# Rounded sample products, split history values, and ones on TensorE at the start of a streaming trunk

### Which function is being tuned?

```python
xn = rms_norm(x, g_mix_pre)
q, k, v, o, ig, fg, glu, xq, gates = split(xn @ w_in)        # D_MODEL 1024, 4 heads x 256
# branch A: mLSTM, per head, b = cumsum(log_sigmoid(f))
d = where(causal, b[j] - b[s] + ig[s], -inf);  a = b + m
m_row = maximum(a, max(d))
s = (q @ k.T) * exp(d - m_row)
num = exp(a - m_row) * (q @ c.T) + s @ v                     # c: carried state, or history
den = exp(a - m_row) * (q @ n) + sum(s)
h = num / maximum(abs(den), exp(-m_row))
c_new = w_old * c + einsum(w_s, v, k)                        # n_new, m_new likewise
y_ml = head_rms_norm(h) * g * sigmoid(o)
# branch B: u = ga * sigmoid(gb); y_cv = silu(layer_norm(causal_dwconv(u, width 31)))
# branch C: y_xa = softmax(xq @ mem_k.T / 16) @ mem_v, memory of 256 tokens
mixed = sum(sigmoid(gate_b) * (y_b @ w_branch_b))
x = x + rms_norm(mixed @ w_out)
x = x + rms_norm((silu(fa) * fb) @ w_ffn_out)                # fa, fb = rms_norm(x) @ w_ffn_in
```

### What does the change do?

TensorE multiplies a matrix of ones with itself 16 times before it waits for anything but the ones. The first two token chunks and the first weight unit are loaded as halves of four k each, and their scaling and products go by halves. Weight units are split one unit further ahead, and the reduction of a chunk comes before the low half. The scores of the history wait for the low half of q k by k. The history values of a head are three rounded products of the halves of U and of the value weights, and the next head's own values go ahead of them. In the sample part, scores, keys and values are stacked at rows 0, 32 and 64 so that one rounded product over 80 rows gives the three terms; these products and the update come later in the order of units. The first 42 convolution taps move to the GLU stage, and the state of the convolution is loaded earlier.

```diff
...
 V_MIX, V_MEM, V_POST, V_FFN, V_FPOST, V_CB, V_HEAD, V_LG, V_LB = range(9)
 NV = 9
 RAW = 11
+STACK = 64 + TS
+SA, SB, SC = (slice(b, b + TS) for b in (0, 32, 64))
 
 
...
         v1 = sb("v1", [P, H, E1], F32, s_h2)
-        kwl = sb("kwl", [P, H, DH], F32, s_h2)
+        s_h2.enter_context(nc.sbuf_tensor("key_gap", [P, H, DH], F32))
         g_th = sb("g_th", [P, 2, NOWN], F32, s_h2)
         rms, l_total = sb("rms", [P, 2, NOWN], F32, s_h2), sb("l_total", [P, NOWN], F32, s_h2)
         s_h2.close()
...
+        s_st = ExitStack()
+        k_st = sb("k_st", [STACK, H, DH], F32R, s_st)
+        v_st = sb("v_st", [STACK, H, E1 + 1], F32R, s_st)
+        s_stk = sb("s_stk", [STACK, H, TS], F32R, s_st)
+        s_st.close()
         q_lo = sb("q_lo", [P, KT, H, P], F32R)
 
 
...
+        def by_head(unit):
+
+            return unit.rearrange("p k c -> p (k c)").rearrange("p (k c) -> p k c", k=KT // 2)
+
+        def value_high(h):
+
+            return vw_hi_b[:, (h - 1) % 2] if h else vw_hi_a
 
         def out_tile(n, width):
 
...
                 sp.dma_start(x_in[:, j % X_RING, :, 0:n], src).then_inc(x_loaded[j % X_RING], 16)
 
             sp.dma_start(cols[:], a["vectors"]).then_inc(vec_loaded, 16)
-            load_x(0)
-            load_x(1)
-            load_w(0)
+            halves = (slice(0, KT // 2), slice(KT // 2, KT))
+            for b, ks in enumerate(halves):
+                for j in range(2):
+                    sp.dma_start(x_in[:, j, ks, 0:P], a["x_chunks"][j][:, ks]).then_inc(x_loaded[j] if b else first_half[j], 16)
+                sp.dma_start(raw(0)[:, ks], a["weights"][0].rearrange("p (k c) -> p k c", k=KT)[:, ks]).then_inc(w_loaded[0] if b else first_half[2], 16)
...
 
-                wait_loaded(pe, u)
+                if u:
+                    wait_loaded(pe, u)
+                else:
+                    pe.wait_ge(first_half[2], 16)
                 out_free(u)
                 if u >= SPLIT:
                     pe.wait_ge(m_lowered, 2)
                     pe.wait_ge(w_lowered, u - SPLIT + 1)
                 for k in range(KT):
                     if u == 0:
+                        if k == KT // 2:
+                            wait_loaded(pe, u)
                         pe.wait_ge(mem_scl[0], k + 1)
                         pe.wait_ge(mem_scl[1], k + 1)
                     if u < SPLIT:
...
                     pe.wait_ge(*((n_scl, j - 3) if j > 3 else (s_done, 1)))
                 nc.tensor.matmul(PS[:, 4 + j % 2, 0:n], ones[0:n], diag[0:n, j % 2, 0:n], start=True, stop=True).then_inc(n_bc, 1)
 
+            pe.wait_ge(ones_set, 1)
+            for _ in range(16):
+                nc.tensor.matmul(PS[:, 7, 0:P], ones[:], ones[:], start=True, stop=True)
             pe.wait_ge(ready, 3)
             for u in range(Q0):
 
...
             def hist_scores(t):
 
                 if t == 0:
-                    pe.wait_ge(q_low, KT)
                     wait_evicted(pe, out_no(WK0 - 1))
                 if t > 1:
                     pe.wait_ge(p_done, t - 1)
                 pe.wait_ge(x_low, t + 1)
                 for k in range(KT):
+                    if t == 0:
+                        pe.wait_ge(q_low, k + 1)
                     for i, (x, q) in enumerate(((x_hi, q_hi), (x_hi, q_lo), (x_lo, q_hi))):
                         last = nc.tensor.matmul(PS[:, t % 2, :], x[:, t % 2, k], q[:, k].rearrange("p h c -> p (h c)"),
...
                     pe.wait_ge(p_sum, HT)
+                    pe.wait_ge(u_low, KT)
                 if h > 1:
                     pe.wait_ge(inter_read, h - 1)
                 for k in range(KT):
-                    last = nc.tensor.matmul(PS[:, 2 + h % 2, 0:DH], U_X[:, k, h], head_tile(h, k), start=k == 0, stop=k == KT - 1)
...
+                    w_hi, w_lo = value_high(h)[:, k], by_head(w_low[:, raw_slot(V0 + 2 * h + k // 4)])[:, k % 4]
+                    for i, (u, w) in enumerate(((U_hi, w_hi), (U_lo, w_hi), (U_hi, w_lo))):
+                        last = nc.tensor.matmul(PS[:, 2 + h % 2, 0:DH], u[:, k, h], w, start=k == 0 and i == 0, stop=k == KT - 1 and i == 2)
                     if k % 4 == 3:
                         last.then_inc(w_used, 1)
...
             for k in range(KT):
                 hist_rows(k)
+            head_values(0)
             for h in range(H):
-                head_values(h)
+                if h + 1 < H:
+                    head_values(h + 1)
                 if h == 1:
                     decays(0)
...
                 if t or hp:
                     pe.wait_ge(at_num, 2 * t + hp)
+                if t:
+                    pe.wait_ge(s_top, 3)
                 for i in range(2):
                     h = 2 * hp + i
-                    last = nc.tensor.matmul(PS[0:n, 2 + i, 0:E1], (sT, sT_s)[t][0:n, h, 0:n], v1[0:n, h], start=True, stop=True)
+                    last = nc.tensor.matmul(PS[0:n, 2 + i, 0:E1 + t], s_stk[:, h] if t else sT[:, h], v_st[:, h] if t else v1[:, h], start=True, stop=True)
                 last.then_inc(at_intra, 1)
                 if t == 0:
                     return
                 pe.wait_ge(at_kw, 1)
+                pe.wait_ge(k_low, 1)
                 pe.wait_ge(state_loaded, 16)
                 for i in range(2):
                     h = 2 * hp + i
...
 
-                n = TS
                 pe.wait_ge(at_num, 4)
...
                     pe.wait_ge(at_C, 1)
                 for i in range(4):
                     h, z = 2 * hp + i // 2, i % 2
-                    last = nc.tensor.matmul(PS[:, 4 + i, 0:E1], kwl[0:n, h, P * z:P * (z + 1)], v1[0:n, h], start=True, stop=True)
+                    last = nc.tensor.matmul(PS[:, 4 + i, 0:E1 + 1], k_st[:, h, P * z:P * (z + 1)], v_st[:, h], start=True, stop=True)
                 last.then_inc(at_U, 1)
 
             def xa_scores(t):
...
             beside = {0: [(scores, 0), (scores, 1), (row_mean, 1)], 1: [(turns, 0)], 2: [(attend, 0, 0)], 3: [(attend, 0, 1), (row_mean, 2)],
-                      6: [(turns, 1)], 7: [(attend, 1, 0)], 8: [(attend, 1, 1)], 10: [(update, 0)],
-                      12: [(xa_scores, 0), (update, 1)], 15: [(xa_turn, 0)], 16: [(xa_scores, 1)], 17: [(xa_sum, 0, range(0, 4))], 18: [(xa_sum, 0, range(4, KT))],
+                      6: [(turns, 1)], 9: [(attend, 1, 0)], 10: [(attend, 1, 1)],
+                      12: [(xa_scores, 0), (update, 0)], 13: [(update, 1)], 15: [(xa_turn, 0)], 16: [(xa_scores, 1)], 17: [(xa_sum, 0, range(0, 4))], 18: [(xa_sum, 0, range(4, KT))],
                       20: [(xa_turn, 1)], 22: [(xa_sum, 1, range(0, 2))], 23: [(xa_sum, 1, range(2, 4))], 24: [(xa_sum, 1, range(4, 6))],
...
             act.wait_ge(vec_loaded, 16)
-            act.wait_ge(x_loaded[1], 16)
+            act.wait_ge(first_half[1], 16)
             for k in range(KT):
+                if k == KT // 2:
+                    act.wait_ge(x_loaded[1], 16)
                 nc.scalar.activation(A_mem[:, k, P:2 * P], x_in[:, 1, k], ACT.Copy, scale=cols[:, V_MEM, k:k + 1]).then_inc(mem_scl[1], 1)
+            act.wait_ge(first_half[0], 16)
             squares(0)
...
-            weight_high(SPLIT)
-            weight_high(SPLIT + 1)
+            for u in range(SPLIT, SPLIT + 3):
+                weight_high(u)
...
                     squares(j)
-                weight_high(u + SPLIT + 2)
+                weight_high(u + SPLIT + 3)
...
+
+                if h == 0:
+                    act.wait_ge(sx_done, HT)
+                if h == 1:
+                    act.wait_ge(w_used, V0)
+                if h == 3:
+                    act.wait_ge(inter_done, 2)
+                for b in range(2):
+                    wait_loaded(act, V0 + 2 * h + b)
+                    nc.scalar.copy(value_high(h)[:, 4 * b:4 * b + 4], by_head(raw(V0 + 2 * h + b))).then_inc(vw_high, 1)
+
             for k in range(KT):
                 if k < KT - 1:
                     act.wait_ge(u_done, k + 1)
                 else:
                     act.wait_ge(w_used, V0)
-                nc.scalar.activation(U_X[:, k].rearrange("p h c -> p (h c)"), PS[:, 2 + k % 2, :], ACT.Copy, scale=cols[:, V_MIX, k:k + 1]).then_inc(u_read, 1)
+                nc.scalar.activation(U_hi[:, k].rearrange("p h c -> p (h c)"), PS[:, 2 + k % 2, :], ACT.Copy, scale=cols[:, V_MIX, k:k + 1]).then_inc(u_read, 1)
+                if k == 3:
+                    value_split(0)
...
                 last.then_inc(de_exp, 1)
 
+            value_split(1)
+            value_split(2)
             keep_inter(0)
+            decay_exp()
             keep_inter(1)
-            decay_exp()
+            value_split(3)
...
 
             def weigh_keys():
+                act.wait_ge(st_zero, 5)
                 act.wait_ge(at_kT, 1)
                 for h in range(H):
-                    last = nc.scalar.activation(kwl[0:TS, h], PS[0:TS, 4 + h // 2, DH * (h % 2):DH * (h % 2 + 1)], ACT.Copy,
```

(139 more changed lines are left out.)

10 lines of the change are left out of this document (7 added, 3 removed).

### What did one profiled run look like?

One profiled execution on the slowest core, in us unless ns is written; L12 is line 12 of the kernel. 1 busy time (PEld: TensorE's weight loads), 2 busy tenths in 40 slices (PEclk: granted clock), 3 DMA queues, 4 the chain that ended last, 5 costly groups with the idle time before them and its releaser, 6 DMA issues.

```text
span 615.6 us, 10388 instructions; the slowest of 8 cores (614.6 to 615.6 us)
## 1 busy us (share of the span) xinstructions
PE 594.5 (97%) x4272; PEld 558.5 (91%) x4272; DVE 283.1 (46%) x748; ACT 140.3 (23%) x299; POOL 18.7 (3%) x44
## 2 busy tenths in 40 slices
PE   3999999999899999999999999999999999999995
PEld 3988999999888888899888899999999999999994
DVE  4577125599767989445753231211114622232003
ACT  5452221242333221101256310000022300001000
POOL 3000000000000000000000000000001000000000
PEclk9999999999999999999999999999999999999998
DMA  8985999178395000184884556688988778988821
GB/s 248 321 276 164 304 298 286 29 232 273 98 116 128 1 0 2 42 267 137 266 281 144 172 186 197 223 277 275 294 270 265 249 265 270 269 276 270 268 90 38
DMA packets 39183, 124.17 MB, mean 202 GB/s; under 512 B 9272, under 2 KB 9912, under 8 KB 38624
## 3 DMA queue, kind: packets, MB, share of 16 engines
q1 hardware_dynamic: 39136, 123.51, 65.9%
HBM read 121.21 MB, written 2.28 MB: 201 GB/s over the span
## 4 chain that ended last, share of the span: by engine, by line
PE 89%; DVE 4%; DMA 3%; ACT 2%; issue 1%; SPq 1%; DVEq 0%; ACTq 0%
PE PS L533 48%; PE PS L948 7%; PE PS L670 6%; PE PS L684 6%; PE PS L566 3%; PE PS L718 3%; PE PS L622 2%; PE PS L653 2%; PE PS L730 2%; DMA w_raw<-in_weights 2%; PE PS L701 2%; PE PS L855 1%; PE PS L879 1%; DMA x_in<-in_x_chunks 1%; SPq L440 1%
## 5 line engine op out<-in xcount | busy, mean ns | idle before, releaser
L533 PE MATMUL PS<-A_own,w_raw 128*128 128x144 f32 (+1 forms) x1152 | 156.0, 293 | 0.0
L533 PEld LDWEIGHTS PS<-A_own,w_raw 128*128 128x128 f32 x1152 | 150.4, 190 | 1.7 <-issue 1.5
L533 PE MATMUL PS<-f_op,w_raw 128*128 128x144 f32 x704 | 87.0, 286 | 0.0
L533 PEld LDWEIGHTS PS<-f_op,w_raw 128*128 128x128 f32 x704 | 86.5, 190 | 0.4 <-issue 0.2
L1551 DVE SCALAR_TENSOR_TENSOR c_out<-ext,taps,c_out 128x174 f32<-128x174 f32 x240 | 76.7, 390 | 0.0
L1750 DVE SCALAR_TENSOR_TENSOR ga<-g_th,PS 128x144 f32<-128x144 f32 x24 | 7.3, 305 | 81.1 <-PE PS L533 81.1
L948 PE MATMUL PS<-G_op,w_raw 128*128 128x144 f32 x352 | 43.3, 286 | 0.0
L948 PEld LDWEIGHTS PS<-G_op,w_raw 128*128 128x128 f32 x352 | 43.2, 190 | 0.0
L1769 DVE TENSOR_SCALAR y_o<-PS,cols 128x144 f32<-128x144 f32 x16 | 5.9, 368 | 50.8 <-ACT l_sq L1224 50.8
L1207 ACT ACTIVATE g_th<-PS 128x144 f32<-128x144 f32 x24 | 7.0, 290 | 92.1 <-PE PS L533 92.1
L670 PE MATMUL PS<-q_hi,x_hi 128*128 128x512 f32 x56 | 22.7, 406 | 1.6 <-DVE q_lo L1573 1.6
(11 more groups left out here) (292 smaller groups left out, 874.0 us busy)
## 6 DMA issues: line engine op xcount, KB each, us to landing
w_raw<-in_weights SPq DMA_DIRECT2D x202, 512.0 KB, 5.3
w_raw<-in_x_rows SPq DMA_DIRECT2D x8, 512.0 KB, 5.4
A_hist<-in_x_chunks SPq DMA_DIRECT2D x7, 512.0 KB, 11.0
x_in<-in_x_chunks SPq DMA_DIRECT2D x3, 512.0 KB, 5.5
C_S<-in_state_c SPq DMA_DIRECT2D x1, 1028.0 KB, 9.5
out_state_s<-C_S SPq DMA_DIRECT2D x1, 1028.0 KB, 8.9
cache_kT<-in_cache_k SPq DMA_DIRECT2D x1, 1024.0 KB, 12.7
cache_v<-in_cache_v SPq DMA_DIRECT2D x1, 1024.0 KB, 10.5
```

The source lines that it names most:

```text
L533: last = nc.tensor.matmul(out_tile(out_no(u), width), raw(u)[:, k], moving(k), start=k == 0, stop=k == KT - 1)
```

### How long did it take before?

| | before |
|---|---|
| median of 3 runs | 618.13 us |
| runs | 618.05, 618.13, 639.54 us |
| profiled execution | 617.36 us, span 615.6 us |
| spans of the 8 cores | 614.6 to 615.6 us |
| TensorE matmul busy | 594.5 us (97%) |
| VectorE busy | 283.1 us (46%) |
| ScalarE busy | 140.3 us (23%) |
| DMA | 124.17 MB, mean 202 GB/s |
| chain that ended last | PE 89%, DVE 4%, DMA 3%, ACT 2% |

### Faster or slower?

New time over old: 1.0107, so slower.

The changed kernel is slower. Against the kernel before on the same chip the ratio is 1.0107, with a 95% interval of 1.0078 to 1.0136. The run that counts for the changed kernel took 624.99 us, and one more execution on record 624.98 us; the kernel before took 618.05 to 618.93 us.

A forecast was written before the change was run, and what follows sets the result against it. TensorE was taken to bound the kernel wherever the change acts, except at the start. Savings of 1.0 + 1.5 + 2.1 + 4.4 = 9.0 us took 618.1 to 609.1 us; predicted 609.0 us, range 605.5 to 613.0.

The forecast's parts named there:

- The terms of the sum: Whole kernel: savings of 1.0 at the start, 1.5 in history scores, 2.1 in history values and 4.4 us in the sample.
- the weight transfer: At the start: TensorE's chain runs through 13.33 us of weight loading, landing at 30.65 us, so little of its lead stays.
- moving convolution taps to the GLU stage only gives VectorE room: VectorE loses convolution taps to the GLU stage, so splits of weights and U were expected just in time; no price given.
- That a stop costs only its own length: Not stated outright: the sum has no term for slower products after TensorE idles; only the opposing case has them.
- its way to the other side: Late splits of values, keys and scores idle TensorE, next products run at 313 ns; ends at 620 us, no separate chance.
- The start: Opening products: ones and half loads bring TensorE about 3.5 us ahead; 1.0 us kept, for the earlier splits.
- The wait of the history scores for all of `q_lo`: History scores: the 1.6 us wait becomes one per k with only the last k late, saving 1.5 us.
- The history values as rounded products: Each of four heads: 8 fp32 products at 3.45 us become 24 rounded ones at 2.93 us, saving 2.1 us in all.
- The sample as rounded products over 80 rows: Sample part: scores pairs 0.97 to 0.24 us twice, update groups 1.93 to 0.48 us twice, saving 4.4 us.
- Two more units of time: Sample part: the operands of the rounded products get two more units in which to be ready; no separate size.

### Why was the prediction wrong?

Forecast were 609.0 us, 1.5% faster, in a range of 605.5 to 613.0; measured were 624.99 us and a ratio of 1.0107, slower by 1%. (The terms of the sum give 609.1, and the weight transfer that it reads as landing at 30.65 us landed at 30.60; nothing hangs on either.)

- **The step that failed: that moving convolution taps to the GLU stage only gives VectorE room.** The prediction counted only what the other stages win by the move and gave the move itself no price. In that stage (39.5 us, of which VectorE was busy 10.5) VectorE does little, but one short thing of it is awaited: the reduction of a token chunk, 1.4 us long, which TensorE needs at the end of the unit in hand. The seven taps (2.2 us) were queued in front of it, in two of the six places at the moment when TensorE needed it, after a product that comes only when a unit is finished. In the kernel before this reduction ended just as TensorE reached it (79.65 and 79.71 us), so nearly all of the taps' time became a stop: TensorE stood idle 2.0 us twice. **This is the main cause.** Only this move, put into the kernel before, made it 5.6 us slower (624.52 against 618.9 us, one run; the mean span of the cores rose from 615.6 to 621.2 us); taking only this out of the changed kernel, by putting the taps behind the reductions, turned 1.0107 into 0.9971 (mean span 618.4 to 612.4 us). The GLU stage shows it directly: 39.5 us before, 43.8 to 45.95 us changed, 39.5 us with the taps behind.
- **That a stop costs only its own length.** Behind these stops of 2 us the granted clock fell to 0.50 for some 3.4 us, on seven of the eight cores, and cost 1.7 us more (a GLU stage of 45.5 against 43.8 us on the core that was spared). The prediction had this only as its way to the other side, and set it at places where operands are late in the value and sample stages. Filling the idle time with products of ones kept the clock at 1.00 on all cores in this stage and left the delay of 4.3 us (a stage of 43.8 us): with only the taps moved into the kernel before, the loss was 0.6% with the filling (ratio 1.0060, interval 1.0039 to 1.0082) and 0.9% without, the second from one run. The slowest core sets the time, and the stretches do not fall on all cores alike: in the profiled execution core 1, the slowest of the six that were not slowed, had three (mean clock 0.985) and a late start, core 2, the fastest, had one (0.993). The spans went from 614.6-615.6 us to 614.8-623.2 us.
- **The start, forecast 1.0 us better, was about 1.5 us worse.** The prediction had TensorE come about 3.5 us ahead by the products of ones and the halved loads, and lose most of it at the mean of the third token chunk. That was right: on core 2 the first 32 entries ended at 15.8 instead of 19.3 us, and TensorE waits 2.4 us at that mean, which comes at 35.4 us as before (35.6). But the first GLU unit began at 64.4 us in the mean of the cores, 62.9 before, since six of eight cores run on at half clock behind that wait, and cores 1 and 4 come to it late (the mean at 37.8 and 38.3 us; before, no core was later than 36.4). Leaving the products of ones out of the changed kernel did not change it (64.5 us). Whether the halved loads make cores 1 and 4 late was not tried.
- **The wait of the history scores for all of `q_lo`, the low half of the turned queries, forecast 1.5 us: right.** The wait of 1.6 us is gone and the stages up to the scores are 1.6 us shorter.
- **The history values as rounded products, forecast 2.1 us: 1.5 us.** The products cost what was said (2.94 us a head against 3.45, with 3.05 once); 0.7 us came back as a wait, since the first head's `v_T` stands behind nine taps and the low half of U.
- **The sample as rounded products over 80 rows, forecast 4.4 us: 1.0 us.** The products did shrink by 3.6 us, twice 0.57 and twice 1.21 (a pair costs 0.40 us and an update group 0.72, not 0.24 and 0.48). But TensorE then waited 1.9 us for `num`, 0.7 us for the state and 0.6 us for a copy by VectorE. "Two more units of time" were given to the operands, yet ScalarE's copy of the first pair (the read-out) came 4.9 us after its product, behind the layer norm's affine (3.5 us, of which 0.8 us were left), a 1.3 us table load and the norm's tanh (1.35 us). Putting the norm behind the read-out brought 2.4 us on core 2 and, with the taps behind the reductions already, turned a ratio of 0.9971 (0.9955 to 0.9987) into 0.9910 (0.9880 to 0.9941), each against the kernel before on its own chip.

With the taps and the norm in other places, all else of the change kept, the kernel is 0.9% faster than before. So the other parts of the change are worth 0.009 of 618.5 us, 5.6 us net, of the 9 forecast; the order on VectorE and ScalarE took more than that away. What each of them would give alone was not measured.

### What carries over to other kernels?

A stage in which an engine is a quarter busy is not free: ask which of its short operations another engine waits for next, and put added work behind them, not just into the stage. When TensorE is the bound, price each new stop of some 2 us at its length plus a possible 1.7 us at half clock behind it, on whichever core has it. When products get shorter, look at what stands ahead of their read-out on ScalarE and VectorE as well as at their operands.

### What did the runs show of the hardware?

- Behind stops of 2.0 us between stretches of full work the granted clock fell to 0.50, for about 3.4 us at a price of 1.7 us, on seven of eight cores at the same place; the eighth kept 1.00. It is not settled by the length of the stop alone: with the taps alone moved, stops of 1.5, 1.8 and 1.9 us at 35 us were followed by it on three cores and one of 1.6 us on a fourth was not, and in the changed kernel cores 3 and 7 stopped for 2.7 and 2.1 us there and kept 1.00. In the profiled kernel before, TensorE's longest stop after the start was 1.6 us (the wait for `q_lo`), with a granted clock of 1.00 on all cores to 600 us; in other executions of it single cores had a mean clock down to 0.992, so it is not always free of such stretches.
- Products of ones on ones kept the clock up through a wait: with 10 of them ahead of the means of three token chunks, where TensorE would have stood idle, the granted clock stayed at 1.00 there on all cores.
- At the very start the first 32 entries of the memory keys ran at 276 to 313 ns each in the kernel before, though the granted clock is recorded as 1.00. With the ones ahead of them, they ran at 223 to 232 ns on five cores (on core 2 1.96 and 5.42 us for 32), the rate of the later ones before (231 ns). Where the second half of the weights came late, the rate could fall again: on core 7, behind a stop of 3.2 us, 24 entries took 7.13 us, 297 ns each, and there the granted clock is recorded as 0.50. So the record shows the second slow stretch and not the first.
